# Moving the input RMSNorm's row factor from ahead of the first matmuls to their evacuation, with the rows loaded in column halves

**Profile.** The page is one execution under the profiler, slowest core; times in us unless marked ns, Lnnn a source line. Parts: engine busy times, 40 slices in busy tenths (PEclk is TensorE's granted clock), DMA queues, the critical chain, the costliest instruction groups (busy, mean ns, idle before and its releaser), DMA issues.

```text
span 300.8 us, 4379 instructions; the slowest of 8 cores (298.7 to 300.8 us)
## 1 busy us (share of the span) xinstructions
PE 289.6 (96%) x1657; PEld 253.0 (84%) x1657; DVE 229.1 (76%) x391; ACT 174.8 (58%) x293; POOL 4.8 (2%) x20
## 2 busy tenths in 40 slices
PE   4899999999999999999999999999999999999992
PEld 2779988879999999999999988888888888888881
DVE  1587747997989598989798989999995548646615
ACT  2568536546486768686666676955975443533420
POOL 1100000000000000000000000000000000000001
PEclk9799999999999999999999999999999999999998
DMA  6997662564545433334444444344468564453003
GB/s 119 303 325 270 252 200 89 163 248 150 223 158 170 139 142 139 143 139 160 147 169 169 167 157 156 142 139 145 161 255 270 169 249 150 143 212 135 0 0 141
DMA packets 8516, 51.22 MB, mean 170 GB/s; under 512 B 1328, under 2 KB 1456, under 8 KB 2864
## 3 DMA queue, kind: packets, MB, share of 16 engines
q1 hardware_dynamic: 8352, 50.95, 49.0%
q10 hardware_dynamic: 144, 0.00, 0.0%
HBM read 49.90 MB, written 1.05 MB: 169 GB/s over the span
## 4 chain that ended last, share of the span: by engine, by line
PE 85%; DVE 7%; DMA 4%; ACT 1%; issue 1%; DVEq 0%; SPq 0%; POOLq 0%; POOL 0%; ACTq 0%
PE ring_ps L348 27%; PE ring_ps L339 22%; PE ring_ps L325 15%; PE side_ps L348 7%; DMA w_raw<-weights 4%; PE ring_ps L425 3%; PE side_ps L457 3%; PE side_ps L482 2%; DVE w_lo L812 2%; PE side_ps L468 2%; DVE att L809 1%; DVE qu L812 1%; DVE kk L812 1%; PE ring_ps L391 1%; PE side_ps L382 1%
## 5 line engine op out<-in xcount | busy, mean ns | idle before, releaser
L606 ACT ACTIVATE w_hi<-w_raw 128x1024 fp32r<-128x1024 f32 x90 | 93.8, 1055 | 63.6 <-PE ring_ps L348 35.1
L812 DVE TENSOR_TENSOR w_lo<-w_raw,w_hi 128x1024 fp32r<-128x1024 f32 x90 | 108.8, 1221 | 19.0 <-ACT w_hi L606 18.3
L339 PE MATMUL ring_ps<-h_both,w_hi 128*128 128x512 f32 x192 | 69.3, 398 | 0.0
L348 PE MATMUL ring_ps<-w_hi,h_both 128*128 128x512 f32 x176 | 55.8, 392 | 0.0
L339 PE MATMUL ring_ps<-h_both,w_lo 128*128 128x256 f32 x192 | 49.8, 280 | 0.0
L325 PE MATMUL ring_ps<-h_both,w_hi 128*128 128x258 f32 x256 | 46.1, 281 | 0.0
L339 PEld LDWEIGHTS ring_ps<-h_both,w_hi 128*128 128x128 f32 x192 | 35.8, 188 | 6.5
L325 PEld LDWEIGHTS ring_ps<-h_both,w_hi 128*128 128x128 f32 x256 | 39.3, 188 | 0.3
L348 PEld LDWEIGHTS ring_ps<-w_hi,h_both 128*128 128x128 f32 x176 | 33.0, 188 | 6.8
L339 PEld LDWEIGHTS ring_ps<-h_both,w_lo 128*128 128x128 f32 x192 | 36.3, 189 | 1.3
L325 PE MATMUL ring_ps<-h_both,w_lo 128*128 128x258 f32 x128 | 36.1, 282 | 0.0
(11 more groups left out here) (122 smaller groups left out, 400.0 us busy)
## 6 DMA issues: line engine op xcount, KB each, us to landing
w_raw<-weights SPq DMA_DIRECT2D x44, 1024.0 KB, 5.1
x_rows<-x SPq DMA_DIRECT2D x2, 512.0 KB, 8.4
w_raw<-weights SPq DMA_DIRECT2D x2, 512.0 KB, 10.5
out<-zc SPq DMA_DIRECT2D x4, 256.0 KB, 2.1
zc<-x SPq DMA_DIRECT2D x1, 512.0 KB, 14.0
prob<-g_post SPq DMA_DIRECT2D x1, 512.0 KB, 7.0
mask<-masks SPq DMA_DIRECT2D x1, 384.0 KB, 9.2
rope<-tables SPq DMA_DIRECT2D x1, 192.0 KB, 6.6
```

Of the source, the lines that this page charges most:

```text
L339: ins = nc.tensor.matmul(dst, w, moving, start=kt == 0 and n == 0, stop=kt == KT - 1 and n == 1)
L348: ins = nc.tensor.matmul(dst, left[:, kt, cols], w[:, a, :], start=kt == 0 and n == 0, stop=kt == KT - 1 and n == 2)
L606: return nc.scalar.activation(dst, src, ACT.Copy)
L812: return nc.vector.tensor_tensor(dst, a, b, ALU.subtract)
```

**Timings so far.**

| | before |
|---|---|
| time, median of 3 runs | 303.17 us (302.97 to 304.05) |
| profiled execution | span 300.8 us on the slowest core |
| TensorE busy (matmul) | 289.6 us, 96% |
| VectorE busy | 229.1 us, 76% |
| ScalarE busy | 174.8 us, 58% |
| GpSimd busy | 4.8 us, 2% |
| DMA | 51.22 MB, 170 GB/s on average |

**Task.**

```
def rmsnorm(x, g):
    return x * rsqrt(mean(x * x, axis=-1) + 1e-6) * g

def hybrid_layer(x, g_pre, g_post, w_in, w_conv, sinks, w_proj_conv, w_proj_attn, w_out):
    h = rmsnorm(x, g_pre)                                  # (2048, 1024)
    xc, bg, cg, zc, q, k, v, za, ga, gb = split(h @ w_in)  # 1024 columns each, k and v 128 each
    ua = silu(zc) * bg * causal_conv3(cg * xc, w_conv)
    ub = silu(za) * sliding_window_attention(rope(q), rope(k), v, sinks)
    merged = sigmoid(ga) * (ua @ w_proj_conv) + sigmoid(gb) * (ub @ w_proj_attn)
    return x + rmsnorm(merged @ w_out, g_post)
```

**Modification.** TensorE transposes the rows of x as they were loaded. VectorE evacuates the transposed rows times the gain, which now lies on the partitions, and the split parts of these unnormalised columns (raw_hi, raw_lo, in buffers that later stages own) feed units 0 to 17. The row roots enter afterwards: as the scale of the first gate's sigmoid, as the scale of the values' copy, and in the rope tables for keys and queries. In the code below the queries and the second half of gate A read `ua_hi` and `ua_lo`, which hold the raw parts of the own rows, and `gate_sigmoids` scales both halves of gate A. For the stages from the convolution on, h is made during the units of the queries: TensorE spreads the roots over PSUM, and VectorE multiplies the raw columns by them in place. The squares move behind the high parts of the early weight units. Own rows are loaded in column halves, the second pair of weights as two units, and the halo rows behind both.

```
             for n in range(TT):
+                load_half_x(TILE_ORDER[n], 0)
+                load_unit(n)
+            for n in range(TT):
+                load_half_x(TILE_ORDER[n], 1)
+            for n in range(TT):
+                load_unit(TT + n)
+            sp.dma_start(halo_rows, x[0:HALO, :]).then_inc(x_loaded[0][0], 16)
             load_pair(2)
             sp.wait_ge(w_lo_ready, 2)
             load_pair(RAW_PAIRS)
...
# TensorE
-            spread_gain()
-            warm_up(3)
+            pe.wait_ge(ident_set, 1)
+            transpose_x(0, 0)
+            warm_up(6)
+            first_high(0, 0)
+            transpose_x(1, 0)
+            first_low_rows(0, 0)
+            first_low_weights(0, 0)
+            first_high(0, 1)
+            first_low_rows(0, 1)
+            first_low_weights(0, 1)
+            for n in range(TT):
+                first_high(1, n)
+            for n in range(TT):
+                first_low_rows(1, n)
+            transpose_x(0, 1)
+            for n in range(TT):
+                first_low_weights(1, n)
+            transpose_x(1, 1)
+            for unit in range(2, SLABS):
...
             for half in range(2):
+                transpose_x(2, half)
             for n in range(TILES):
                 kv_tile(n)
-                if n == 0:
-                    for half in range(2):
-                        transpose_h(2, half)
             for unit in range(Q, Q + 2 * SLABS):
-                slab_unit(unit, s, USE_Q + TT * half, h_hi, h_lo, own_cols)
+                slab_unit(unit, s, USE_Q + TT * half, ua_hi, ua_lo, token_cols)
+                if unit == Q:
+                    spread_rstd()
...
# ScalarE
-            input_squares(TILE_ORDER[0])
+            input_hi(0, 0)
             weights_hi(0)
-            for half in range(2):
-                input_hi(0, half)
-            input_squares(TILE_ORDER[1])
+            input_hi(1, 0)
             weights_hi(1)
-            input_hi(1, 0)
+            for n in range(TT):
+                input_hi(n, 1)
             weights_hi(2)
             weights_hi(3)
-            input_hi(1, 1)
-            input_squares(TILE_ORDER[2])
-            for unit in (KV, KV_LAST, Q, Q + 1):
-                weights_hi(unit)
+            weights_hi(KV)
+            input_squares(TILE_ORDER[0])
+            weights_hi(KV_LAST)
+            input_squares(TILE_ORDER[1])
+            input_hi(2, 0)
+            weights_hi(Q)
+            input_hi(2, 1)
+            weights_hi(Q + 1)
             gate_sigmoids(0, 0)
             v_hi(0)
-            for half in range(2):
-                input_hi(2, half)
+            input_squares(TILE_ORDER[2])
...
# VectorE
+            def input_gain(n, half):
+                t = TILE_ORDER[n]
+                dve.wait_ge(x_transposed, raw_count(n, half))
+                tiles = slice(half * SLABS, (half + 1) * SLABS)
+                mult(raw_full[t][:, tiles, :], rows_ps(n)[:, tiles, :],
+                     gpre_cols[:, tiles].unsqueeze(2).broadcast_to([P, SLABS, P])).then_inc(raw_ready, 1)
+            def scale_own(half):
+                tiles = slice(half * SLABS, (half + 1) * SLABS)
+                dve.wait_ge(rstd_spread, 1)
+                mult(zc[:, tiles, :], zc[:, tiles, :],
+                     rstd_ps[:, HALO:HALO + T].unsqueeze(1).broadcast_to([P, SLABS, T])).then_inc(h_scaled, 1)
+            def scaled_lo(half):
+                tiles = slice(half * SLABS, (half + 1) * SLABS)
+                dve.wait_ge(h_hi_ready, half + 1)
+                minus(h_lo[:, tiles, HALO:HALO + T], zc[:, tiles, :], f32(h_hi[:, tiles, HALO:HALO + T]))\
+                    .then_inc(h_ready, 1)
...
-            nc.vector.tensor_copy(gpre_wide, gpre_cols[:, :].unsqueeze(2).broadcast_to([P, KT, P]))\
-                .then_inc(gpre_widened, 1)
-            dve.wait_ge(gpre_ready, 1)
-            for half in range(2):
-                input_norm(0, half)
+            input_gain(0, 0)
+            input_lo(0, 0)
+            input_gain(1, 0)
             weights_lo(0)
-            for half in range(2):
-                input_lo(0, half)
-            input_norm(1, 0)
+            input_lo(1, 0)
             weights_lo(1)
-            input_norm(1, 1)
-            input_lo(1, 0)
+            for n in range(TT):
+                input_gain(n, 1)
+            for n in range(TT):
+                input_lo(n, 1)
             weights_lo(2)
             weights_lo(3)
-            input_lo(1, 1)
+            weights_lo(KV)
             for half in range(2):
-                input_norm(2, half)
-            for unit in (KV, KV_LAST, Q, Q + 1):
-                weights_lo(unit)
-            for half in range(2):
-                input_lo(2, half)
+                input_gain(2, half)
+            weights_lo(KV_LAST)
+            input_lo(2, 0)
+            weights_lo(Q)
+            input_lo(2, 1)
+            weights_lo(Q + 1)
```

More of the change, by code:

```diff
@@ L134, in build @@
         za_sig, za_rows = (gates[:, 1, t, :].rearrange("p (a n) -> p a n", a=2) for t in (1, 0))
-        gpre_wide = prob[:, 0, :, :].rearrange("p h k -> p (h k)").rearrange("p (c n) -> p c n", n=P)
         gpost = prob[:, 1, :, :].rearrange("p h k -> p (h k)")
-        halo_rows, halo_normed = (zc[:, first:first + SLABS, :].rearrange("p a n -> p (a n)") for first in (0, SLABS))
-        x_normed_rows = [halo_normed] + [gates[:, 0, t, :] for t in range(TT)]
+        halo_rows = gates[:, 1, 0, :]
+        halo_cols = gates[:, 1, 1, :].rearrange("p (c n) -> p c n", n=P)
+        raw_hi, raw_lo = ([halo.rearrange("p s h n -> p (s h) n")] + [own[:, :, t * P:(t + 1) * P] for t in range(TT)]
+                          for halo, own in ((pt_hi[:, :, :, :], ua_hi), (pt_lo[:, :, :, :], ua_lo)))
+        raw_full = [halo_cols] + [zc[:, :, t * P:(t + 1) * P] for t in range(TT)]
+        squares = [conv[:, 0:SLABS, :].rearrange("p a n -> p (a n)")] +                   [prob[:, k, :, :].rearrange("p h k -> p (h k)") for k in range(2)]
+        rstd_wide = gates[:, 0, 0, HALF:HALF + TILES * P].rearrange("p (t n) -> p t n", n=P)
         y_rows = zc[:, :, :].rearrange("p (t a) n -> p t (a n)", t=TT)
@@ L184, in y_bank @@
             return side_ps[:, TT * half + t, :]
-        x_loaded = [sem(f"x_loaded{t}") for t in range(TILES)]
+        x_loaded = [[sem(f"x_loaded{t}_{half}") for half in range(2 if t else 1)] for t in range(TILES)]
         gpre_loaded = sem("gpre_loaded")
@@ L191, in build @@
         gpost_loaded = sem("gpost_loaded")
-        first_loaded = [sem(f"first_loaded{i}") for i in range(2)]
+        first_loaded = [sem(f"first_loaded{i}") for i in range(2 * 2)]
+        rope_loaded = sem("rope_loaded")
         w_loaded = [sem(f"w_loaded{i}") for i in range(RAW_PAIRS)]
@@ L199, in build @@
         root_consts_set = sem("root_consts_set")
-        gpre_widened = sem("gpre_widened")
-        gpre_ready = sem("gpre_ready")
         x_mean_ready = sem("x_mean_ready")
         x_rstd_ready = sem("x_rstd_ready")
-        x_normed = sem("x_normed")
-        h_transposed = sem("h_transposed")
+        x_transposed = sem("x_transposed")
+        raw_ready = sem("raw_ready")
+        raw_hi_ready = sem("raw_hi_ready")
+        raw_lo_ready = sem("raw_lo_ready")
+        rstd_widened = sem("rstd_widened")
+        rstd_spread = sem("rstd_spread")
+        rope_scaled = sem("rope_scaled")
+        h_scaled = sem("h_scaled")
         h_hi_ready = sem("h_hi_ready")
@@ L263, in own_cols, with raw_count @@
             return slice(HALO + t * P, HALO + (t + 1) * P)
+        def raw_count(n, half):
+            return (TT * half + n if n < TT else TT * n + half) + 1
         block = ctx.enter_context(nc.Block())
@@ L272, in load_pair, with load_half_x, load_unit @@
                     .then_inc(w_loaded[pair % RAW_PAIRS], 16)
[L274 to L279, removed]
-                    .then_inc(first_loaded[unit], 16)
-            load_pair(1)
-            load_x(TILE_ORDER[2])
+            def load_half_x(t, half):
+                cols = slice(half * HALF, (half + 1) * HALF)
+                sp.dma_start(input_rows(t)[:, cols], x[t * P:(t + 1) * P, cols]).then_inc(x_loaded[t][half], 16)
+            def load_unit(unit):
+                pair, side = divmod(unit, 2)
+                sp.dma_start(w_raw[:, pair, side, :], weights[PAIRS[pair], :, side * COLS:(side + 1) * COLS])\
+                    .then_inc(first_loaded[unit], 16)
+            for n in range(TT):
[6 more added lines that the diff above has]
+            sp.dma_start(halo_rows, x[0:HALO, :]).then_inc(x_loaded[0][0], 16)
             load_pair(2)
@@ L364, in warm_up, with transpose_x @@
                                      start=True, stop=True)
[L366 to L374, removed]
+            def transpose_x(n, half):
                 t = TILE_ORDER[n]
-                pe.wait_ge(x_normed, TT * n + half + 1)
-                if n >= 2:
-                    pe.wait_ge(h_ready, TT * (n - 2) + half + 1)
```

(157 more changed lines are left out.)

31 lines of the change are left out of this document (11 added, 20 removed).

**Estimate beforehand.** It took the first weights' load as the bound, with TensorE dense from 20 us. 25.9 us plus 0.3 put the queries at 36.2 to 36.7; with 0.5 for handovers, about 1 us behind: 304.2 us, range 301.6 to 306.4.

**After the run.** New time over old: 1.0241, so slower.

The changed kernel takes 310.11 us (median of 4 runs, 309.58 to 310.41) where the kernel before takes 303.07 us (median of 4 runs, 301.82 to 304.05). It is 7 us slower: 1.0241 times as long, 95% interval 1.0201 to 1.0281. Some executions of either kernel run in a slower state, in which the cores of one die show a lower clock, and all times and ratios here leave these out. The profiled execution after has a span of 308.5 us on its slowest core, before it was 300.8 us.

The account below looks back on a forecast made before the run.

Parts of the forecast that it names:

- the chain of loads, splits and transposes, summed by durations: Everything before the first query matmul, summed in the new order: 25.9 us from the ready first high weights.
- handovers: Added handovers between engines before the queries: some 0.5 us, leaving the first query matmul about 1 us behind the old one.
- the spread of the roots: An extra term of 0.3 us added to the 25.9 us sum up to the queries.
- units 2 and 3: The first stage's weight units 2 and 3 on TensorE, before the queries: 5.0 us.
- The wait ahead of unit 2: TensorE waits for gain, high columns and high weights of unit 2, all behind the last transposes: 2.4 us.
- the clock: No term for it in the sum to the first query matmul; matmuls priced at 0.21 us wide and 0.11 narrow.
- the core that the old start was read from: Old first query matmul taken as 35.92 us; the new one put about 1 us behind it.
- making h fits beside the queries' matmuls: In the queries' stage, making h was said to fit beside the matmuls; no time was added for it.
- only the start of the queries counts: TensorE is busy without a gap from 20 us, so only an earlier first query matmul, at 35.92 us, pays.
- the first weights land near 9 us: First weights' load, 0.79 MB instead of 1.05 up to its end, lands near 9 us; high part ready at 10 to 10.5.
- The other side: First weights by 7.5 us and VectorE's order cheaper than summed: queries 2.5 us earlier, 300.9 us; over 0.5% faster, chance 0.20.

**Why the prediction was wrong.**

It forecast 304.2 us, 1 us over the kernel before, with no change as the likeliest outcome and a range up to 306.4; the changed kernel took 310.1 us, 7 us over the 303.1 us before. The loss was several times the forecast one. Three steps failed: TensorE's clock was left out of the sum, the old start was read from a core that the clock had slowed, and making h was taken to be free.

**The main cause.** The new order of the first stage makes TensorE wait where it was busy, and the granted clock falls to half after these waits. TensorE transposes the second column halves of the rows too late, the gain, the high part of the columns and the high weights of unit 2 queue up behind them, and unit 2 starts 2.4 us late. With those two transposes alone moved ahead of unit 1's matmuls the kernel took 306.86 us, beside 310.93 us for the changed kernel on the same chip: 4.1 of the 8.2 us that separated it there from the kernel before (302.72 us). With the low part of the second half of h moved and ten warm-up matmuls added as well it took 304.66 us. So these three account for 6.3 of 8.2 us. Of the 1.9 us left, 1.0 lies before the queries, where the fastest cores of that run took 25.7 us from the first high weights to the first query matmul and full-clock cores of the kernel before 24.7, and 0.7 behind their start; what causes them is not shown.

**The sum, on the slowest core of each kernel.** The first high weights start at 9.63 us and not at 10.20: 0.6 us won. From there to the first query matmul it took 25.7 us before (10.20 to 35.92) and 32.15 us after (9.63 to 41.78): 6.4 us lost. Both figures hold some of the lower clock. At the full clock this way took 24.7 us before (9.76 to 34.46) and 28.3 us after (7.09 to 35.37). So 3.6 us of the loss are the order, and 2.9 us the clock, which cost 3.9 us after and 1.0 us before. From the first query matmul to the end it took 264.9 us before and 266.7 us after: 1.8 us lost. Together 7.7 us, the difference of the spans.

**Step: the chain of loads, splits and transposes, summed by durations.** It was nearly right. From the ready high weights to the first query matmul the prediction had 25.9 us, and 0.5 for handovers; its 0.3 us for the spread of the roots lie behind that matmul (38.12 us on the same core) and do not count. That is 26.4 us, and at the full clock it was 27.2 us (8.13, where the first high weights end, to 35.37 us). Most of the difference is units 2 and 3, 5.6 us for 5.0. The wait ahead of unit 2 was forecast as 2.4 us and measured as 2.39, put down to the high weights of unit 2.

**Step: the clock.** This term was missing: the sum priced every matmul at the full clock, 0.21 us. It was the largest error of the sum, 3.9 us on the slowest core. There the clock was 0.68 from 10 to 15 us, 0.64 from 15 to 20 and 0.66 from 25 to 30, each time in or right after a stretch in which TensorE was little busy (1.99 us of the 5 from 5 to 10, 2.61 of the 5 from 20 to 25), and the full stretch from 15 to 20 us held 17 matmuls in place of 24. The trace of before had shown the sign, on its slowest core, core 5:

```profile
5.00:10.00 5.00, 2.42 (x11) 2.07 (x12) 1.58 (x3) 1.15 (x2) 0.74 (x2) 0.81 0.81 136
```

TensorE was 2.42 of 5 us busy there, the clock 0.81, and the core was 1.0 to 2.1 us longer than all the others. With 20 warm-up matmuls on zeros put into the waits of the changed kernel, seven of eight cores had a clock of 1.00 from 10 to 30 us, and no core took more than 29.5 us from the first high weights to the first query matmul, where the slowest had taken 32.15. The kernel then took 307.92 us, 1.0193 times the kernel before in place of 1.0241 and 1.0266 (95% interval 1.0163 to 1.0224; the two others begin at 1.0201 and 1.0236). The traces show the effect more firmly than the times.

The Trainium skill, page "TensorE: Matmul & The Clock Gate", section "What's actually happening", says that the array runs at half rate unless activity releases it, and that the moment of switching depends on where the work falls in a free-running window. The traces agree in this much: the clock fell after stretches of little work, and in one execution of the same program the mean clocks of the eight cores were 0.978 to 0.998. The window itself no trace here shows.

**Step: the core that the old start was read from.** The prediction compared its sum, at the full clock, with a first query matmul at 35.92 us. That was the slowest core, itself held up by the clock; core 0 of the kernel before starts its queries at 33.56 us and cores 1 to 4 between 34.05 and 34.46. With its handovers the sum stood at 36.7 to 37.2 us, so compared like with like it was already 2.5 to 3 us behind the middle of these cores, and not 1.

**Step: "making h fits beside the queries' matmuls", and only the start of the queries counts.** This failed. VectorE had idle time in that stage, but its instructions run in order: the low part of the second half of h stood behind the next weight unit, the rotation of the queries began at 52.64 us where it was 51.34 (core 5 of each), although the queries' matmuls had begun 0.5 us sooner there, and the third transpose of queries waited 1.7 us where it had waited 0.2. With that one instruction moved into VectorE's wait for the keys, that wait was 0.5 to 0.6 us on every core, and the stages from the first query matmul on were 1.0 us shorter. That is 1.0 of the 1.8 us lost there; the rest is open.

**Step: the first weights land near 9 us.** The landing was roughly as forecast, but that the halved loads won anything is not shown. In the profiled execution ScalarE starts on the first weights at 7.09 to 9.63 us on the eight cores, where it was 8.79 to 10.20 before. In a second execution of the changed kernel it was 8.94 to 10.36, as late as before.

**The other side.** The forecast of 300.9 us for the best case needed the first weights by 7.5 us and a VectorE order that costs less than summed. Four cores had the weights by 7.09 us and still had spans of 302.2 us at best, where the slowest span before was 300.8: the order cost what had been summed, and a little more.

**What to carry to other kernels.**

When a change makes TensorE wait in a stage that was dense, price the work that follows at both levels of the clock, and read the old start from cores at the same clock as the sum: here the slowest core hid 1.0 us of the 3.6 us that the new order cost. Removing steps from the path to the first product does little if the next operands are prepared behind an instruction that TensorE takes late: write down for each engine which instruction stands ahead of the one that is needed, and move the producer (here two transposes) before adding anything. Added work on an engine with idle time was free here only where it was placed in the wait, and not behind the next piece of its steady work.

**What was not expected of the hardware.**

The same waits gave very different losses by core: at 2.4 us of wait ahead of unit 2, cores 4 and 5 kept a clock of 1.00 from 20 to 25 us, and cores 2 and 3, whose first high weights also started at 7.09 us, fell to 0.66 and came to 303.8 and 304.1 us in place of 302.5 and 302.2. The time of a kernel on eight cores is that of the unluckiest. And warm-up matmuls are no free insurance: with 12 of them ahead of the first product they took 3.1 us on cores that ran at the full clock, and 5.3 us, the pace of 1.2 GHz, on the core with the latest rows, where they held the first product up by 2.3 us.
